# Router logits on four column strips of TensorE, with a turning product, and another order of the small products around the last output-projection tiles

### What is the reference?

```python
x = layer_norm(ALPHA * x + h, ln_mix_g, ln_mix_b)
...
probs = jax.nn.softmax((x2d @ router_w).astype(jnp.float32), axis=-1)
grp = probs.reshape(N, N_EXPERT_GROUPS, EXPERTS_PER_GROUP)
group_score = lax.top_k(grp, TOP_K)[0].sum(-1)
g_sel = jnp.argmax(group_score, axis=-1)
in_group = jnp.take_along_axis(grp, g_sel[:, None, None], axis=1)[:, 0]
top_vals, top_local = lax.top_k(in_group, TOP_K)
...
x = layer_norm(ALPHA * x + m.reshape(B, S, D), ln_ffn_g, ln_ffn_b)
```

### What does the change do?

The logits of a tile are made in two steps. `logit_strips` takes the router weights (128 x 16 of each of eight blocks) as the stationary side and moves the 128 token columns; block `k` goes to column strip `k % 4`, so two blocks are added in each of four strips of PSUM. ScalarE copies the 128 x 128 result (`logits_T`), and `router_logits` multiplies it, as the stationary side, by a 0/1 matrix of 16 columns from `cst`: this adds the four strips and turns the result to tokens x experts. The order of the small products is new: tile 0's strips go ahead of (2, 3), tile 1's strips and tile 0's turn ahead of (3, 3), and after the last tile come tile 2's strips, tile 3's transposes, the turns of 1 and 2, 2 fillers, tile 3's strips, 1 filler and its turn. ScalarE takes tile 3's copy ahead of its deviation. VectorE scales the logits of tiles 0 to 2 between tile 3's moments and its inverse deviation.

```diff
+        lgT = [at(f"lgT{s}", [P, P], F32, 136 + s / 2) for s in range(2)]
...
-        cst = tiny("cst", [P, 112])
+        cst = tiny("cst", [P, 128])
...
+        lg_strips, lg_sb = sem("lg_strips"), sem("lg_sb")
...
-            pool.dma_start(cst, c_square[3, :, 0:112]).then_inc(small_in, 16)
+            pool.dma_start(cst, c_square[3]).then_inc(small_in, 16)
...
 
 
 
-            def router_logits(t):
+            def logit_strips(t):
 
                 pe.wait_ge(x1T_sb, t + 1)
                 for k in range(KT):
-                    mm = pe.matmul(ps[:, 2 * t, 0:NE], x1T[t % 2][:, k * P:(k + 1) * P], rwg[:, k],
-                                   start=(k == 0), stop=(k == KT - 1))
-                mm.then_inc(logits, 1)
+                    at_ = slice(k % 4 * STRIP, k % 4 * STRIP + NE)
+                    mm = pe.matmul(ps[at_, 2 * t, 0:P], rwg[:, k], x1T[t % 2][:, k * P:(k + 1) * P],
+                                   start=(k < 4), stop=(k >= 4))
+                mm.then_inc(lg_strips, 1)
+
+            def router_logits(t):
+
+                pe.wait_ge(lg_sb, t + 1)
+                pe.matmul(ps[:, 2 * t + 1, 0:NE], lgT[t % 2], cst[:, 112:128], start=True, stop=True).then_inc(logits, 1)
 
             order = [(c, t) for c in range(2) for t in range(NT)]
             order += [(2, 0), (2, 1), (3, 0), (3, 1), (2, 2), (3, 2), (2, 3), (3, 3)]
...
                     transpose_z(0)
                 elif (c, t) == (2, 3):
                     transpose_z(1)
-                    router_logits(0)
+                    logit_strips(0)
                 elif (c, t) == (3, 3):
                     transpose_z(2)
+                    logit_strips(1)
+                    router_logits(0)
                 tok = slice(t * P, (t + 1) * P)
                 for half in range(2):
                     if c == 0:
...
             def keep_running(times):
 
                 for _ in range(times):
-                    pe.matmul(ps[:, 5, 0:P], ident, ones, start=True, stop=True)
-
+                    pe.matmul(ps[:, 0, 0:P], ident, ones, start=True, stop=True)
+
+            logit_strips(2)
+            transpose_z(3)
             router_logits(1)
             router_logits(2)
-            transpose_z(3)
-            keep_running(5)
+            keep_running(2)
+            logit_strips(3)
+            keep_running(1)
             router_logits(3)
             keep_running(27)
             pe.wait_ge(sel_ready, 1)
...
 
                 act.wait_ge(x1_T, t + 1)
                 if t >= 2:
-                    act.wait_ge(logits, t - 1)
+                    act.wait_ge(lg_strips, t - 1)
                 act.activation(x1T[t % 2], ps[:, 2 * t:2 * t + 2].rearrange("p a c -> p (a c)"), ACT.Copy
                                ).then_inc(x1T_sb, 1)
 
+            def logits_T(t):
+
+                act.wait_ge(lg_strips, t + 1)
+                if t >= 2:
+                    act.wait_ge(logits, t - 1)
+                act.activation(lgT[t % 2], ps[:, 2 * t, 0:P], ACT.Copy).then_inc(lg_sb, 1)
+
             def standardise(t):
 
                 act.wait_ge(nmr_ready, t + 1)
                 act.activation(x1[:, t], x1[:, t], ACT.Identity, scale=rstd[:, t], bias=nmr[:, t]).then_inc(ln1_scaled, 1)
 
-            for t in range(NT - 2):
-                deviation(t, lnv, 4 * t + 4, lsd)
-                z_T(t)
-                standardise(t)
-            deviation(NT - 2, lnv, 4 * NT - 4, lsd)
-            z_T(NT - 2)
-            deviation(NT - 1, lnv, 4 * NT, lsd)
-            z_T(NT - 1)
+            deviation(0, lnv, 4, lsd)
+            z_T(0)
+            standardise(0)
+            deviation(1, lnv, 8, lsd)
+            z_T(1)
+            logits_T(0)
+            standardise(1)
+            deviation(2, lnv, 12, lsd)
+            z_T(2)
+            logits_T(1)
+            logits_T(2)
+            z_T(3)
+            deviation(3, lnv, 16, lsd)
+            logits_T(3)
             act.activation(warm, cst[:, 36:37], ACT.Exp)
-            act.wait_ge(rv, NT + 2)
+            act.wait_ge(rv, NT + 3)
             act.activation(pr, pr, ACT.Exp).then_inc(r_exp, 1)
             standardise(NT - 2)
             standardise(NT - 1)
...
                 dve.wait_ge(chain, at + 2)
                 dve.bn_aggr(mv[:, t], stats[:, t]).then_inc(chain, 1)
 
+            rv_at = [0]
+
+            def link(ins):
+                rv_at[0] += 1
+                ins.then_inc(rv, 1)
+                dve.wait_ge(rv, rv_at[0])
+
+            def scaled_logits(t):
+
+                dve.wait_ge(logits, t + 1)
+                rv_at[0] += 1
+                dve.scalar_tensor_tensor(pr[:, t], ps[:, 2 * t + 1, 0:NE], rstd[:, t, 0:1], lshift, ALU.mult, ALU.add
+                                         ).then_inc(rv, 1)
+
             dve.wait_ge(xr_in, 16)
             for t in range(NT):
                 dve.wait_ge(wo_done, t + 1)
...
                                          ps[:, 2 * t:2 * t + 2].rearrange("p a c -> p (a c)"),
                                          ALU.mult, ALU.add).then_inc(lnv, 1)
                 moments(t, x1[:, t], lnv, 4 * t + 1)
+                if t == NT - 1:
+                    link(dve.tensor_copy(vt, cst[:, 16:20].unsqueeze(2).to_broadcast([P, NT, 2])))
+                    for s in range(NT - 1):
+                        scaled_logits(s)
                 dve.wait_ge(lnv, 4 * t + 4)
                 inverse(t, lsd, lrstd)
                 dve.wait_ge(lrstd, 3 * t + 3)
                 dve.scalar_tensor_tensor(nmr[:, t], mv[:, t, 0:1], -1.0, rstd[:, t], ALU.mult, ALU.mult).then_inc(nmr_ready, 1)
 
-            rv_at = [0]
-
-            def link(ins):
-                rv_at[0] += 1
-                ins.then_inc(rv, 1)
-                dve.wait_ge(rv, rv_at[0])
-
             def over_e(v):
                 return v.unsqueeze(2).to_broadcast([P, NT, NE])
 
-            dve.tensor_copy(vt, cst[:, 16:20].unsqueeze(2).to_broadcast([P, NT, 2]))
-            for t in range(NT):
-                dve.wait_ge(logits, t + 1)
-                ins = dve.scalar_tensor_tensor(pr[:, t], ps[:, 2 * t, 0:NE], rstd[:, t, 0:1], lshift, ALU.mult, ALU.add)
-                if t < NT - 1:
-                    rv_at[0] += 1
-                    ins.then_inc(rv, 1)
-                else:
-                    link(ins)
+            scaled_logits(NT - 1)
+            dve.wait_ge(rv, rv_at[0])
             link(dve.tensor_reduce(c4[:, 0], pr, AX.X, ALU.max))
             link(dve.tensor_tensor(pr, pr, over_e(c4[:, 0]), ALU.subtract))
             dve.wait_ge(r_exp, 1)
...
     sq[3, :, 88:95] = HALF * np.arange(7)
     sq[3, :, 24:28] = np.arange(4)
     sq[3, :, 36] = EPS
+    for s in range(4):
+        sq[3, s * STRIP:s * STRIP + NE, 112:128] = np.eye(NE)
     for r in range(HPG):
         a, m = divmod(r, 2)
         sq[4, r * 2 + m, a * HD:(a + 1) * HD] = 1.0
```

### What does the profiler show before the change?

How to read it: one execution, slowest core, us unless ns; L and a number is a source line. 1 busy time by engine, 2 the same in 40 slices (tenths; PEclk the granted TensorE clock), 3 DMA queues, 4 the chain that set the end, 5 groups by cost and what they waited for, 6 DMA issues and landing times.

```text
span 933.4 us, 16911 instructions
## 1 busy us (share of the span) xinstructions
PE 878.2 (94%) x7296; PEld 511.9 (55%) x7296; DVE 398.8 (43%) x635; ACT 258.2 (28%) x470; POOL 71.4 (8%) x92
## 2 busy tenths in 40 slices
PE   7999999999999999989896889999999999999796
PEld 5788788777888878822221344556533333333242
DVE  4379875866587655570220010220021412521137
ACT  3322543444367223230220101311120211122111
POOL 1150000000000010004000100000011101100100
PEclk9999999999999999899896889999999999999998
DMA  7793131212213456959899999999999999999972
GB/s 255 212 338 131 47 128 53 90 47 91 91 68 117 154 216 260 387 205 416 302 410 403 383 400 415 397 393 412 398 407 388 416 396 394 412 409 417 407 307 92
DMA packets 75096, 262.74 MB, mean 281 GB/s; under 512 B 6197, under 2 KB 25801, under 8 KB 60176
## 3 DMA queue, kind: packets, MB, share of 16 engines
q1 hardware_dynamic: 67664, 240.21, 66.5%
q0 software_dynamic: 7360, 21.48, 6.7%
HBM read 250.56 MB, written 15.81 MB: 285 GB/s over the span
## 4 chain that ended last, share of the span: by engine, by line
PE 72%; DMA 9%; DVE 7%; SPq 5%; ACT 3%; issue 3%; POOL 1%; DVEq 0%; POOLq 0%; ACTq 0%
PE ps L1084 16%; PE ps L725 9%; PE ps L730 9%; PE ps L726 9%; PE ps L1107 8%; PE ps L1095 6%; PE ps L1131 3%; SPq L474 3%; DMA raw_e<-in_expert_w_down 3%; SPq L480 2%; DMA raw_e<-in_expert_w_gate_up 2%; PE ps L1257 2%; PE ps L1145 1%; ACT sc L1345 1%; PE ps L1070 1%
## 5 line engine op out<-in xcount | busy, mean ns | idle before, releaser
L1084 PE MATMUL ps<-raw_e,xt_strip 128*32 128x512 f32 x1920 | 216.2, 604 | 14.6 <-DMA raw_e<-in_expert_w_gate_up 13.8
L1084 PEld LDWEIGHTS ps<-raw_e,xt_strip 128*32 128x32 f32 x1920 | 60.9, 110 | 163.6 <-issue 133.3
L1945 DVE TENSOR_TENSOR strip<-strip,ps 64x1536 f32<-64x1536 f32 (+2 forms) x18 | 24.2, 1343 | 236.5 <-ACT strip L1462 236.4
L725 PE MATMUL ps<-xh,hi_m 128*128 128x512 f32 x288 | 114.7, 398 | 0.0
L726 PE MATMUL ps<-xl,hi_m 128*128 128x512 f32 x288 | 112.4, 390 | 0.0
L1462 ACT ACTIVATE strip<-ps 64x1536 f32<-64x1536 f32 (+2 forms) x18 | 20.0, 1111 | 285.5 <-PE ps L1084 215.1
L1107 PE MATMUL ps<-raw_e,hT 128*32 128x512 f32 x800 | 92.8, 603 | 4.6 <-DMA raw_e<-in_expert_w_down 4.6
L1560 DVE TENSOR_TENSOR lo_m<-raw_m,hi_m 128x2048 fp32r<-128x2048 f32 x27 | 61.9, 2291 | 49.3 <-ACT hi_m L1291 49.2
L1593 DVE SCALAR_TENSOR_TENSOR cacc<-hg,cwt,cacc 128x512 f32<-128x512 f32 x120 | 82.2, 746 | 0.0
L1095 PE MATMUL ps<-raw_e,xt_strip 128*32 128x256 f32 x1280 | 74.0, 394 | 2.0 <-DMA raw_e<-in_expert_w_gate_up 2.0
L730 PE MATMUL ps<-xh,lo_m 128*128 128x512 f32 x288 | 71.6, 390 | 0.8 <-DVE lo_m L1607 0.4
(11 more groups left out here) (314 smaller groups left out, 937.7 us busy)
## 6 DMA issues: line engine op xcount, KB each, us to landing
raw_e<-in_expert_w_gate_up SPq DMA_DIRECT2D x112, 1024.0 KB, 21.3
raw_e<-in_expert_w_down SPq DMA_DIRECT2D x62, 1024.0 KB, 21.6
raw_m<-in_w_in SPq DMA_DIRECT2D x20, 1024.0 KB, 5.3
raw_e<-in_expert_w_gate_up SPq DMA_DIRECT2D x32, 512.0 KB, 12.6
yd<-zeros POOLq DMA_DIRECT2D x8, 512.0 KB, 8.7
raw_m<-in_w_o SPq DMA_DIRECT2D x4, 1024.0 KB, 7.5
yt<-yd SPq DMA_DIRECT2D x4, 1024.0 KB, 8.1
gtab<-grow POOLq DMA_DIRECT2D x3, 768.0 KB, 8.6
```

Source lines behind the costliest of these rows:

```text
L725: pe.matmul(dst, a1, b1, start=first, stop=False)
L1084: mm = pe.matmul(ps[at_, bank + g], xt[:, c, g * STRIP:(g + 1) * STRIP], w[:, s * 512:(s + 1) * 512], start=(c == 0), stop=(c == GU - 1))
```

### What were the times without the change?

| quantity | before |
|---|---|
| median of 3 runs | 934.1 us (930.95 to 938.31) |
| the profiled execution: time, span | 935.35 us, 933.4 us |
| TensorE busy (weight loads beside it) | 878.2 us (511.9 us), 94% of the span |
| VectorE, ScalarE busy | 398.8 us, 258.2 us |
| mean transfer rate over the span | 281 GB/s |
| transfer rate from 394 to 398, 398 to 402, 402 to 406 us | 364, 14, 84 GB/s |
| transfer rate from 422 to 426 us | 427 GB/s |
| granted TensorE clock from 370 to 380, 380 to 390, 394 to 398 us | 1.00, 0.83, 0.57 |

### What did the forecast say?

The bound was taken to be a serial chain through the router, 8.9 us after the last projection. It would become 5.6 us, 3.3 less; minus 0.3 us added ahead, 3.0 us remain, giving 931.0 us, range 927.0 to 934.5.

### What happened to the run time?

Change in run time: -0.4%.

The changed kernel takes 929.5 us (median of 20 runs, 928.01 to 933.3) against 933.1 us for the kernel before (20 runs, 930.95 to 939.3). The ratio is 0.996, with a 95% interval of 0.9945 to 0.9976, which is 2.2 to 5.1 us at 933.1 us. The profiled execution has a span of 931.3 us (933.4 before) and took 933.3 us, the slowest of the 20, so the shares of the gain are read from the router's stretch, and the end from the medians.

What follows compares the result with a forecast made beforehand.

Steps and rivals of the forecast that it cites:

- a serial chain from the last projection through the router: From TensorE's last output projection tile to VectorE's routing of all tokens; every expert step was said to wait for it.
- The length put on that chain, 8.9 us: Time in the kernel before from the last projection's end, 376.63 us, to the end of tile 3's logits, near 385.5.
- The cost of the strips: Router logits on TensorE: 16 passes of 128 columns were to take 0.5 to 0.9 us, against 1.7 to 2.05 before.
- The sum of the new chain, 5.6 us: After the last projection: VectorE's sum, transposes, ScalarE's copy, strips, small copy, turning product and hand-overs were to total 5.6 us.
- the hand-overs: Passing work between engines on the new router chain, put at 0.5 us in all.
- The forecast of 0.3 us more ahead of the last projection tile: Tile 1's strips and tile 0's turn add 1.1 us there, less some 0.8 saved on tile 0's logits.
- The clock: Strongest way to a loss: shorter fillers leave TensorE at half clock into row selection (5.07 us) and the first expert step.
- the forecast of 3.3 us less on the chain: The router chain after the last projection was to fall by 3.3 us, to 5.6 us.
- The mechanism feared: TensorE at half clock in the row selection and first expert step, which costs 4 to 5 us; end about 936 us.
- That the gain reaches the end: The 3.0 us left from the router chain should shorten the whole time, as an earlier start restarts the weight stream earlier.
- the weight stream waits for the first expert step: Transfers move only 14 GB/s from 398 to 402 us, since the full ring of expert weights waits for that step.

### Why was the prediction right, and where its terms were off?

The main cause of the gain from 933.1 to 929.5 us is that the router's logits are made by products that take 0.56 to 0.68 us a tile in place of 1.69 to 2.05 us. In the traces TensorE's clock also stays at full speed behind them (1.00 from 380 to 384 us, 0.58 before). With these products and TensorE's old order (ScalarE's and VectorE's new order kept), the kernel took 929.78 us, as fast as with the whole change and 0.45% faster than before; the old products in a better order took 933.63 us and gained nothing that can be told from nothing (-0.4 us, -2.3 to +1.7). How much of the gain goes through the shorter chain and how much through the clock no variant separates, but the runs allow an estimate. Among those with a mean granted clock of 0.976 to 0.978 the median is 932.8 us before (12 of the 35 taken beside the variants), 930.4 with the change (8 of 20) and 929.6 with the new products in the old order (7 of 12). So some 2.4 to 3.2 us of gain stay at a like clock, from few runs.

- **That the time is set by a serial chain from the last projection through the router.** It held. The time from VectorE's sum of the last tile to the scaling of its logits fell from 8.84 to 4.95 us. With 15 us of extra products on that chain the first row index came 11.3 us later than before the change, and the time was 12.6 us (9.8 to 15.4) longer. The length put on that chain, 8.9 us, held some 1.65 us of half clock (see the clock, below).
- **The cost of the strips, forecast at 0.5 to 0.9 us for 16 passes and put at 0.9 in the sum.** It took 0.68 us for tile 3 and 0.56 where the passes ran back to back, which is 35 ns a pass (0.56 over 16), against 106 ns for the old form (1.69 over 16). The projection's products start 0.23 us apart with 512 moving columns, so that a pass of 128 columns would take some 57 ns alone, an estimate; at 35 ns the strips overlap. The load of the stationary side is shorter as well: its records are 96 ns long with 16 columns and about 190 ns with 128 in the old products. How the saving divides between the two no run shows. The Trainium skill, in "TensorE: Matmul & The Clock Gate", section "LDWEIGHTS (loading the stationary operand)", says that a load takes time by its number of columns; worked out from its formula, 128 columns take 107 ns, an estimate. The old pace of 106 ns agrees with that, but the lengths of the load records do not: they are about 190 ns with 128 columns and 96 with 16, which is not in proportion to the columns. For one tile alone the new form saves little, since the copy and the turn undo its layout: from tile 3's strips to its scaling 1.46 us passed (380.51 - 379.05), against 1.69 for the old product at full clock. The saving is larger where several tiles stand in a row: with the old order, the strips of tiles 1 and 2 and three turns took 2.14 us (377.38 - 375.24) in place of 3.48 for the old products of these two tiles.
- **The sum of the new chain, 5.6 us.** It was too long: 4.95 us. The strips took 0.68 in place of 0.9, the transposes 1.11 in place of 1.2, and the hand-overs about 0.2 in place of 0.5 (4.95 less 1.23, 1.11, 1.03, 0.68, 0.28 and the turn's 0.39). The forecast of 0.3 us more ahead of the last projection tile was off as well; it was 0.0, since tile 0's logits got 1.1 us shorter (1.69 to 0.56), not 0.8, and tile 1's strips and tile 0's turn took 0.89 us (0.56 + 0.33), not 1.1.
- **The clock.** The prediction had it only as the way to a loss, and took lengths at half clock for the price of the products. In the traces it went the other way: the granted clock from 380 to 384 us rose from 0.58 to 1.00, and the row selection took 3.64 us in place of 5.07. Behind the last projection tile, transposes, ten fillers and tile 3's logits took 5.38 us before (1.20 + 2.13 + 2.05) and would take 3.73 at full clock (0.92 + 1.12 + 1.69, from traces of variants). So 1.65 of the 3.9 us saved on the chain are the clock's, an estimate, and with the 1.43 of the row selection about 3.1 of the 5.2 us at the row index in this pair of traces. That the forecast of 3.3 us less on the chain came near is therefore partly luck: it counted this clock as a cost of the old products' length. The part in the row selection is not safe: with the strips and the old order it took 4.99 us and the kernel was no slower. The mechanism feared is real, though. Without the 27 fillers behind the logits TensorE came back from its idle time at a clock of 0.50, the row selection took 6.32 us, and the time was 933.2 us, so that no gain was left that can be told from nothing. The change keeps these 27 fillers.
- **That the gain reaches the end.** It did, by 3.6 us where 3.0 was forecast; the forecast of 931.0 us was 1.5 us high, of which 1.0 is its start from a median of 934.1 us of three runs. From 396 to 400 us the changed kernel moved only 95 GB/s, as the one before moved 14 from 398 to 402: the weight stream waits for the first expert step, as forecast. In the profiled execution the first row index is 5.2 us earlier relative to VectorE's sum. The 1.5 us between that and the gain by the ratio (3.7 us) is not explained; the interval of the measured gain reaches 5.1 us, so there may be nothing to explain. In the same trace the scatter of the slots, their read-back and the gather of rows took 6.33, 5.48 and 7.40 us against 5.73, 4.97 and 6.75 before, under about the same weight traffic, 1.8 us more in all; in the five traces of variants they came to 17.5 to 18.2 us (17.5 before, 19.2 after), so this trace of the changed kernel is an unlucky one there.

### What carries over to other kernels?

A product with few output columns takes less of TensorE's time with the small matrix as the stationary side, spread over column strips, than with the large block as the stationary side: here 35 ns a pass against 106 ns, while a small copy and a 0/1 product of some 0.7 us (0.28 + 0.39) undo the layout. For a lone product on the chain this nearly cancels (1.46 us against 1.69); it pays where several such products stand in a row (2.14 us against 3.48). Look for it on a serial chain that lets a weight stream stop: a row index that came 11.3 us later cost about as much at the end (12.6 us), while one that came 5.2 us earlier gave 3.7. Before you take a length from a chain as the price of an instruction, read the granted clock of that stretch. Keep the fillers that hold TensorE's clock through a wait of some 7 us: without them the row index came 3.6 us later here, and the kernel took 933.2 us in place of 929.5.

### What did the runs show of the hardware that was not expected?

Products with 16 moving columns and a 128-column stationary side were recorded as TensorE busy without a gap, and yet the granted clock fell while they ran or just behind them: to 0.50 from 381 to 384 us in the kernel before and from 383 to 386 us in the one with its order changed. With the strips it stayed at 1.00 from 380 to 388 us in all four traces in which fillers followed. That these products bring the fall is not shown by two traces, and the clock also fell without them, in the row selection: to 0.70 from 388 to 392 us with the strips in the old order.

The clock in the row selection differs between traces whose TensorE work just before it is the same: 3.64 us in the changed kernel, 4.99 us with the old order on TensorE. The Trainium skill, in "TensorE: Matmul & The Clock Gate", part 1, says that the clock gate's effect varies from run to run of one kernel. For the mean over an execution the runs agree: in the 35 runs of the kernel before it was 0.963 to 0.982, and the slowest (940.91 us) had the lowest, the fastest (929.66 us) the highest. For the row selection no run shows it, since each kernel has one trace.

ScalarE's load of the table for the exponential (1.28 us, from 380.04) now ends on the chain: the exponential starts at 381.44 us, 0.2 us behind the end of VectorE's subtraction at 381.26. Before, the load had ended 2.6 us ahead of the exponential (383.66 and 386.29 us).
